# Eight low parts moved to one engine's queue, and the last output tile split in halves

## The chip, the cores and the metric

The kernel runs on one core of one Trainium2 chip. The engines are named as in the profile: PE (TensorE, matmuls; PEld its weight loads), DVE (VectorE), ACT (ScalarE), POOL (GpSimd) and SP (SyncE, which here only issues transfers). The metric is the device time of one execution in microseconds (us). All engines run their own queues in order, and wait for each other through semaphores.

## The reference

One encoder layer, applied with the same weights to 512 prompt tokens and to 256 sample tokens (768 tokens, six tiles of 128, in the kernel), all in float32:

```
h = rmsnorm(x, g_mix);  z = h @ w_in
qa, ka, va, qb, kb, vb, ga, gb = split(z)
ya = axial_gqa(qa, ka, va) @ w_a_out
yb = dilated_attention(qb, kb, vb) @ w_b_out
mixed = sigmoid(ga) * ya + sigmoid(gb) * yb        # 768 x 1024
x = x + mixed @ w_out
x = x + square(relu(rmsnorm(x, g_mlp) @ w_up)) @ w_down
y = rmsnorm(x, g_final)
```

## The kernel before, in words

To multiply in near float32 accuracy, each operand is split in two: a high part (ACT copies it, rounded, into a tile with `_hi` in its name) and a low part, the rest (`_lo`, made by a subtraction on POOL or DVE). Each product is three matmuls: high by high, low by high and high by low (lines 845 to 847).

The weights come through a ring of 16 slots of 128x512 (`ring_whole`). For each chunk of weights SP issues the load, ACT makes `ring_hi` (L1130) and POOL makes `ring_lo` (L794, called a cut here). A chunk can be loaded only when the block of weights that held its slot before is used up. The order of the whole work is one list, `steps`, written by `make_schedule()`; every engine walks this list and takes what is its own, in that order. So the place of an entry in the list sets its place in the queue of its engine.

The change touches two places.

**The hand-over from the mixers to the output projection.** The block `ga1` (gate products) is followed by `ya1` (the second half of branch A's projection, eight units of 12 matmuls with 384 columns) and by `wo0` (the output projection, six units, one for each token tile, each of 8 steps k of three matmuls with 512 columns). After each `ya1` unit DVE does two operations: it multiplies the product by the gate into `mix_part` (L1749), which frees the PSUM bank of the unit, and adds `mix_part` to `mixed` (L1752). The banks alternate, so PE can start a unit only when L1749 of the unit but one before is done. Channels 0 to 3 of `mixed` (`mixed_0`) are complete before `ya1` begins; channel c from 4 to 7 (`mixed_1`) is complete after the `ya1` units 2(c-4) and 2(c-4)+1. For each channel c ACT then makes the high part (`mix_hi`, L1341; called h0 to h7 here) and another engine the low part (`mix_lo`, l0 to l7): POOL l0 to l3 (L806), DVE l4 to l7 (L1820). Each is 128x768. The high parts overwrite `act_hi`, which `ga1` reads, so none starts before `ga1` ends. Unit 0 of `wo0` waits, before its step k, for low part k and for the cut of weight chunk k; the cuts for its steps 4 to 7 stand among the low parts in POOL's queue. The places are written by hand, as a table from the `ya1` unit to the entries behind it; it stands in the diff below.

**The end.** The last tile, number 2 of `FINISHED`'s order `(2, 24)`, gets eight partial sums from PSUM (L1583), of which the last two close its left and its right 512 columns. Then ACT sums the squares of all 1024 columns and takes the root (`norm`: L1169 with its accumulator read, L1171), DVE takes the reciprocal (L1400) and scales by it and by `gain_fin` (L1401), and SP stores the tile (L787). The tile before it, number 5, goes the same way just ahead, and each engine handles the two in order.

Of the kernel before, what the change touches and what calls it, by code (L numbers as in the profile page):

```python
# [20 lines left out]
F32 = mybir.dt.float32  # L21
F32R = mybir.dt.float32r
ALU = mybir.AluOpType
ACT = mybir.ActivationFunctionType
# [119 lines left out]
def make_schedule():  # L144
# [183 lines left out]
        behind["gb0", i + 1] = [("spread", c, seq, g) for g in range(B_GROUPS)]  # L328
    behind["gb0", 3].append(("sum_b", 0))

    for i, cs in {0: ["h0"], 1: ["h1"], 2: ["h4", "h2", "l0", "l1", "l2"], 3: ["h3", "l4", "l3"], 4: ["h5"],
                  5: ["l5"], 6: ["h6"], 7: ["l6", "h7", "l7"]}.items():
        behind["ya1", i] = [({"h": "mix_hi", "l": "mix_lo"}[c[0]], int(c[1])) for c in cs]
    for name in ("ya0", "gb0", "yb0", "gb1", "yb1", "ga1", "ya1"):
        for i in range(8):
# [66 lines left out]
def build(nc, x_prompt, x_sample, w_in, w_a_out, w_b_out, w_out, g_mix, q_gain, k_gain, g_mlp, w_up,  # L402
# [14 lines left out]
    with ExitStack() as ctx:  # L417
# [3 lines left out]
        def sem(name):  # L421
            return ctx.enter_context(nc.semaphore(name))
# [191 lines left out]
        ob_ready = sem("ob_ready")  # L614
        mixed_done = sem("mixed_done")
        mix_hi = sem("mix_hi")
        mix_ready_0 = sem("mix_ready_0")
        mix_ready_1 = sem("mix_ready_1")
        x2_landed = [sem(f"x2_landed{i}") for i in range(TILES)]
        relu_done = sem("relu_done")  # L620
        u_squared = sem("u_squared")
# [93 lines left out]
        def _(sp):  # L715
# [60 lines left out]
            with sp.Fori(1, MLP_STEPS) as i:  # L776
# [3 lines left out]
                for name, early in (("B11", 6), ("B12", 2), ("B22", 0), ("B21", 0)):  # L780
# [1 line left out]
                    if name != "B21":  # L782
                        sp.wait_ge(unit_done, i * 21 + (N_UNITS - early))
                    send(slots_of[name], rows)
            for n, (t, _) in enumerate(FINISHED):
                sp.wait_ge(y_ready, n + 1)
                sp.dma_start(y_rows(t), x2[:, t, :]).then_inc(y_out, 16)  # L787
            sp.wait_ge(y_out, 16 * TILES)


        @block.gpsimd
        def _(pool):
# [4 lines left out]
            for s in steps:  # L797
                if s[0] == "hi":
                    n = s[1]

                    pool.wait_ge(hi_cut, n + 1)
                    cut_lo(n % RING)
                elif s[0] == "mix_lo" and s[1] < 4:
                    c = s[1]
                    pool.wait_ge(mix_hi, mix_order.index(c) + 1)
                    pool.tensor_tensor(act_lo[:, c, :], mixed_0[:, c, :], act_hi[:, c, :].bitcast(F32),  # L806
                                       ALU.subtract).then_inc(mix_ready_0, 1)

            def cut_b(i, name, sums):

# [31 lines left out]
        def _(pe):  # L842
# [11 lines left out]
            def unit(name, i, end):  # L854
# [13 lines left out]
                for k in range(begin, end):  # L868
# [4 lines left out]
                        pe.wait_ge(lo_cut, first_chunk + k + 1)  # L873
                    if name == "wo0" and i == 0:

                        pe.wait_ge(*((mix_ready_0, k + 1) if k < 4 else (mix_ready_1, k - 3)))
                    slot = (first_chunk + k) % RING
                    if token_major:
                        cols = tokens_of(name, i)
# [241 lines left out]
        def _(act):  # L1121
# [46 lines left out]
            def norm(x_ap, junk, n):  # L1168
                act.activation(junk, x_ap, ACT.Square, accum_out=ssq[:, n % 2:n % 2 + 1]).then_inc(squares, 1)  # L1169
                act.wait_ge(squares, n + 1)  # L1170
                act.activation(rms[:, n % 2:n % 2 + 1], ssq[:, n % 2:n % 2 + 1], ACT.Sqrt, scale=1.0 / D,  # L1171
                               bias=eps[:, :]).then_inc(roots, 1)
# [201 lines left out]

            for n, (t, adds) in enumerate(FINISHED):

                act.wait_ge(added, 24 * (MLP_STEPS - 1) + adds)
                if n >= 2:
                    act.wait_ge(y_ready, n - 1)
                junk = (FIRST_SLOT + 2 * (n % 2)) % RING  # L1380
                norm(x2[:, t, :], ring_whole[:, junk:junk + 2, :].rearrange("p a b -> p (a b)"), TILES + n)


        @block.vector
        def _(dve):
# [273 lines left out]
            for s in steps:  # L1659
# [154 lines left out]
                elif kind == "up":  # L1814
                    square_up(0, s[1], True)
                    after_square(0, s[1], True)
                elif kind == "mix_lo" and s[1] >= 4:
                    c = s[1]
                    dve.wait_ge(mix_hi, mix_order.index(c) + 1)
                    dve.tensor_tensor(act_lo[:, c, :], mixed_1[:, c - 4, :], act_hi[:, c, :].bitcast(F32),  # L1820
                                      ALU.subtract).then_inc(mix_ready_1, 1)

            def output(n):
                t = FINISHED[n][0]
# [20 lines left out]
                    if n in (1, 3):  # L1845
                        output(2 * r - 2 + n // 2)
            output(4)
            output(5)


def rope_angles(pos, dim, theta):
# [52 lines left out]
```

## Time and profile before

| | |
|---|---|
| median of 3 runs (lowest to highest) | 1124.66 us (1124.23 to 1126.61) |
| the profiled execution: its time, its span | 1124.3 us, 1122.5 us |
| PE busy | 1095.2 us, 98% of the span |
| DVE, ACT, POOL busy | 623.0 us (55%), 442.7 us (39%), 445.8 us (40%) |
| mean granted TensorE clock | 0.997 of full speed |
| the chain that ended last | PE 91%, DVE 5%, issue 2%, ACT 1% |

The span goes from the first to the last instruction of the profiled execution; the 1.8 us between it and the time of that execution lie outside the trace. PE is busy nearly all the time, so what counts is the few places where it waits, and what comes after its last matmul.

### The profile page before, as it was taken

How to read it: one execution, taken by the hardware profiler on the slowest of the kernel's cores; microseconds unless marked ns; L12 is line 12 of the kernel's file. 1: busy time of each engine (PE TensorE's matmuls, PEld its weight loads, DVE VectorE, ACT ScalarE, POOL GpSimd, SP SyncE). 2: the span in 40 equal slices, each digit the busy share in tenths (PEclk: the TensorE clock that was granted, in tenths of full speed). 3: DMA queues.
4: the chain of work that ended last, by engine and by line, in shares of the span. 5: the costliest groups of instructions: out<-in, count | busy, mean ns of one | idle time of the engine just before them, and what ended most of it. 6: DMA issues, size and time to landing. Idle time of an engine off the chain costs nothing.

```text
span 1122.5 us, 16637 instructions
## 1 busy us (share of the span) xinstructions
PE 1095.2 (98%) x6138; PEld 974.5 (87%) x6138; DVE 623.0 (55%) x1043; ACT 442.7 (39%) x870; POOL 445.8 (40%) x268
## 2 busy tenths in 40 slices
PE   7899999999999999999999989999999999999997
PEld 6787788888889989999889879899898989899995
DVE  6466544555553345124425965757575755657577
ACT  6526555555655213133124423334142423334233
POOL 5322011020112314044422756647374747557360
PEclk9999999999999999999999999999999999999999
DMA  9511020202020302032522011222213021222202
GB/s 302 176 34 43 16 61 1 77 1 76 1 75 4 110 6 94 1 95 75 187 75 75 25 70 58 75 75 75 75 40 105 4 93 56 75 75 75 75 0 112
DMA packets 46180, 77.09 MB, mean 69 GB/s; under 512 B 6704, under 2 KB 17328, under 8 KB 46128
## 3 DMA queue, kind: packets, MB, share of 16 engines
q1 hardware_dynamic: 43760, 72.09, 19.3%
q10 hardware_dynamic: 2368, 4.30, 1.1%
q8 instruction: 34, 0.56, 0.2%
q14 instruction: 18, 0.15, 0.0%
HBM read 73.17 MB, written 3.19 MB: 68 GB/s over the span
## 4 chain that ended last, share of the span: by engine, by line
PE 91%; DVE 5%; issue 2%; ACT 1%; DMA 0%; SPq 0%; DVEq 0%; ACTq 0%
PE unit_ps L845 12%; PE unit_ps L846 11%; PE unit_ps L847 11%; PE score_ps L845 7%; PE score_ps L846 7%; PE score_ps L847 7%; PE out_ps L989 3%; PE unit_ps L1030 3%; PE unit_ps L1032 3%; PE unit_ps L1031 3%; PE turn_ps L965 3%; PE turn_ps L1032 2%; PE turn_ps L1030 2%; PE turn_ps L1031 2%; PE out_ps L1030 2%
## 5 line engine op out<-in xcount | busy, mean ns | idle before, releaser
L794 POOL TENSOR_TENSOR ring_lo<-ring_whole,ring_hi 128x512 fp32r<-128x512 f32 x172 | 225.9, 1342 | 435.2 <-ACT ring_hi L1130 435.1
L845 PE MATMUL score_ps<-act_hi,ring_hi 128*128 128x384 f32 x512 | 171.3, 335 | 0.0
L846 PE MATMUL score_ps<-act_lo,ring_hi 128*128 128x384 f32 x512 | 171.1, 334 | 0.0
L847 PE MATMUL score_ps<-act_hi,ring_lo 128*128 128x384 f32 x512 | 171.0, 334 | 0.0
L845 PE MATMUL unit_ps<-ring_hi,act_hi 128*128 128x512 f32 x336 | 144.0, 429 | 1.1 <-DVE mix_part L1749 1.1
L846 PE MATMUL unit_ps<-ring_lo,act_hi 128*128 128x512 f32 x336 | 132.1, 393 | 0.0
L847 PE MATMUL unit_ps<-ring_hi,act_lo 128*128 128x512 f32 x336 | 132.0, 393 | 0.0
L813 POOL TENSOR_TENSOR ring_lo<-ring_whole,ring_hi 128x1024 fp32r<-128x1024 f32 x32 | 79.7, 2500 | 127.9 <-DVE tx_raw L1528 127.9
L1130 ACT ACTIVATE ring_hi<-ring_whole 128x512 fp32r<-128x512 f32 x172 | 102.9, 626 | 33.6 <-DMA ring_whole<-in_w_in 13.6
L845 PEld LDWEIGHTS score_ps<-act_hi,ring_hi 128*128 128x128 f32 x512 | 96.1, 188 | 0.3
L846 PEld LDWEIGHTS score_ps<-act_lo,ring_hi 128*128 128x128 f32 x512 | 96.1, 188 | 0.3
L847 PEld LDWEIGHTS score_ps<-act_hi,ring_lo 128*128 128x128 f32 x512 | 96.1, 188 | 0.0
L845 PEld LDWEIGHTS unit_ps<-ring_hi,act_hi 128*128 128x128 f32 x336 | 75.2, 224 | 15.9 <-issue 6.2
L820 POOL TENSOR_TENSOR u_lo<-u_raw,u_hi 128x768 fp32r<-128x768 f32 x32 | 66.5, 2090 | 56.5 <-ACT u_hi L1153 55.1
L1583 DVE TENSOR_TENSOR x<-x,unit_ps 128x512 f32<-128x512 f32 x96 | 63.8, 685 | 44.8 <-PE unit_ps L1032 44.8
L845 PE MATMUL unit_ps<-act_hi,ring_hi 128*128 128x384 f32 x256 | 87.0, 340 | 0.3 <-DVE mix_part L1749 0.2
L847 PE MATMUL unit_ps<-act_hi,ring_lo 128*128 128x384 f32 x256 | 85.7, 335 | 0.0
L846 PE MATMUL unit_ps<-act_lo,ring_hi 128*128 128x384 f32 x256 | 85.6, 334 | 0.0
L847 PEld LDWEIGHTS unit_ps<-ring_hi,act_lo 128*128 128x128 f32 x336 | 75.2, 224 | 9.7
L846 PEld LDWEIGHTS unit_ps<-ring_lo,act_hi 128*128 128x128 f32 x336 | 76.1, 226 | 7.8
L1518 DVE SCALAR_TENSOR_TENSOR u_raw<-score_ps,relu 128x384 f32<-128x384 f32 x64 | 35.5, 554 | 76.9 <-ACT relu L1166 76.9
L1144 ACT ACTIVATE ring_hi<-ring_whole 128x1024 fp32r<-128x1024 f32 x32 | 33.8, 1056 | 110.0 <-DMA ring_whole<-in_w_down 106.9
(238 smaller groups left out, 2190.6 us busy)
## 6 DMA issues: line engine op xcount, KB each, us to landing
ring_whole<-in_w_up SPq DMA_DIRECT2D x64, 256.0 KB, 4.5
ring_whole<-in_w_down SPq DMA_DIRECT2D x64, 256.0 KB, 2.9
ring_whole<-in_w_in SPq DMA_DIRECT2D x48, 256.0 KB, 4.7
ring_whole<-in_w_in SPq DMA_DIRECT2D x64, 128.0 KB, 2.9
ring_whole<-in_w_out SPq DMA_DIRECT2D x16, 256.0 KB, 4.1
xT<-in_x_turned SPq DMA_DIRECT2D x16, 192.0 KB, 3.9
x_in<-in_x_prompt SPq DMA_DIRECT2D x4, 512.0 KB, 8.2
ring_whole<-in_w_a_out SPq DMA_DIRECT2D x16, 128.0 KB, 2.8
```

What stands on the lines that cost most here:

```text
L794: pool.tensor_tensor(ring_lo[:, slot, :], ring_whole[:, slot, :], ring_hi[:, slot, :].bitcast(F32), ALU.subtract).then_inc(lo_cut, 1)
L813: pool.tensor_tensor(operand(name, ring_lo, tx_lo), operand(name, ring_whole, tx_raw), operand(name, ring_hi, tx_hi).bitcast(F32), ALU.sub ...
L820: pool.tensor_tensor(u_lo[:, at], u_raw[:, at], u_hi[:, at].bitcast(F32), ALU.subtract).then_inc(u_ready_pool, 1)
L845: pe.matmul(out, sta[0], mov[0], start=first, stop=False)
L846: pe.matmul(out, sta[0], mov[1], start=False, stop=False)
L847: return pe.matmul(out, sta[1], mov[0], start=False, stop=last)
L1030: pe.matmul(out, u[0], hi[:, q, :], start=start and q == 0, stop=False, skip_group_check=True)
L1031: pe.matmul(out, u[0], lo[:, q, :], start=False, stop=False, skip_group_check=True)
L1032: last = pe.matmul(out, u[1], hi[:, q, :], start=False, stop=q == 1, skip_group_check=True)
L1130: act.activation(ring_hi[:, slot, :], ring_whole[:, slot, :], ACT.Copy).then_inc(hi_cut, 1)
L1518: dve.scalar_tensor_tensor(u_raw[:, BLOCK_AT[h, c // 2], c % 2, :], score_ps[v % 2][:, 0:HALF], 0.0, relu[:, v % 2, :], ALU.max, ALU.mult) ...
L1583: dve.tensor_tensor(part, part, bank_of[which][r % 2][:, :], ALU.add if plus else ALU.subtract)\
```

## The change

The table that places the high and the low parts behind the `ya1` units is written anew: the high parts come in the order 0 to 7, and each low part directly behind its high part. POOL makes all eight low parts; DVE makes none of them any more, and one semaphore (`mix_ready`) counts them. At the end, the last tile's squares are summed in two halves of 512 columns, the first as soon as the left half is complete. The mean of the first sum plus EPS becomes the bias of the root (one small ACT operation more). DVE scales the two halves one after the other, and SP stores each by itself.

```diff
-    for i, cs in {0: ["h0"], 1: ["h1"], 2: ["h4", "h2", "l0", "l1", "l2"], 3: ["h3", "l4", "l3"], 4: ["h5"],
-                  5: ["l5"], 6: ["h6"], 7: ["l6", "h7", "l7"]}.items():
+    for i, cs in {0: ["h0", "l0", "h1", "l1"], 1: ["h2", "l2", "h3", "l3"], 2: ["h4", "l4"], 4: ["h5", "l5"],
+                  6: ["h6", "l6"], 7: ["h7", "l7"]}.items():
         behind["ya1", i] = [({"h": "mix_hi", "l": "mix_lo"}[c[0]], int(c[1])) for c in cs]
...
-            for n, (t, _) in enumerate(FINISHED):
+            for n, (t, _) in enumerate(FINISHED[:-1]):
                 sp.wait_ge(y_ready, n + 1)
                 sp.dma_start(y_rows(t), x2[:, t, :]).then_inc(y_out, 16)
-            sp.wait_ge(y_out, 16 * TILES)
+            for j in range(2):
+                t, cols = FINISHED[-1][0], slice(j * COLS, (j + 1) * COLS)
+                sp.wait_ge(y_ready, TILES + j)
+                sp.dma_start(y_rows(t)[:, cols], x2[:, t, cols]).then_inc(y_out, 16)
+            sp.wait_ge(y_out, 16 * (TILES + 1))
...
-                elif s[0] == "mix_lo" and s[1] < 4:
+                elif s[0] == "mix_lo":
                     c = s[1]
                     pool.wait_ge(mix_hi, mix_order.index(c) + 1)
-                    pool.tensor_tensor(act_lo[:, c, :], mixed_0[:, c, :], act_hi[:, c, :].bitcast(F32),
-                                       ALU.subtract).then_inc(mix_ready_0, 1)
+                    pool.tensor_tensor(act_lo[:, c, :], mixed[c // 4][:, c % 4, :], act_hi[:, c, :].bitcast(F32),
+                                       ALU.subtract).then_inc(mix_ready, 1)
...
-                        pe.wait_ge(*((mix_ready_0, k + 1) if k < 4 else (mix_ready_1, k - 3)))
+                        pe.wait_ge(mix_ready, k + 1)
...
-                act.wait_ge(added, 24 * (MLP_STEPS - 1) + adds)
                 if n >= 2:
                     act.wait_ge(y_ready, n - 1)
                 junk = (FIRST_SLOT + 2 * (n % 2)) % RING
+                if n == TILES - 1:
+
+                    for j, total in enumerate((x_eps[:, 0:1], x_ms[:, 0:1])):
+                        act.wait_ge(added, 24 * (MLP_STEPS - 1) + adds - 1 + j)
+                        act.activation(ring_whole[:, junk + j, :], x2[:, t, j * COLS:(j + 1) * COLS], ACT.Square,
+                                       accum_out=total).then_inc(squares, 1)
+                        act.wait_ge(squares, 2 * TILES + 2 * j)
+                        if j == 0:
+                            act.activation(total, total, ACT.Identity, scale=1.0 / D,
+                                           bias=eps[:, :]).then_inc(squares, 1)
+                            act.wait_ge(squares, 2 * TILES + 1)
+                    act.activation(rms[:, n % 2:n % 2 + 1], x_ms[:, 0:1], ACT.Sqrt, scale=1.0 / D,
+                                   bias=x_eps[:, 0:1]).then_inc(roots, 1)
+                    continue
...
-                elif kind == "mix_lo" and s[1] >= 4:
-                    c = s[1]
-                    dve.wait_ge(mix_hi, mix_order.index(c) + 1)
-                    dve.tensor_tensor(act_lo[:, c, :], mixed_1[:, c - 4, :], act_hi[:, c, :].bitcast(F32),
-                                      ALU.subtract).then_inc(mix_ready_1, 1)
...
-            output(5)
+            t, n = FINISHED[-1][0], TILES - 1
+            dve.wait_ge(roots, TILES + n + 1)
+            link(dve.reciprocal(rms[:, n % 2:n % 2 + 1], rms[:, n % 2:n % 2 + 1]))
+            for j in range(2):
+                half = x2[:, t, j * COLS:(j + 1) * COLS]
+                dve.scalar_tensor_tensor(half, half, rms[:, n % 2:n % 2 + 1], gain_fin[:, j * COLS:(j + 1) * COLS],
+                                         ALU.mult, ALU.mult).then_inc(y_ready, 1)
```

What this makes of the queues is seen in the built programs. First POOL's queue around `ya1` before the change, from the cuts of all earlier weights to those behind the last low part (`ring_lo` is a cut, `act_lo` a low part; `mixed_0` holds channels 0 to 3, `mixed_1` channels 4 to 7):

```order
L794 TENSOR_TENSOR ring_lo<-ring_whole,ring_hi 128x512 [waits hi_cut] x97
L806 TENSOR_TENSOR act_lo<-mixed_0,act_hi 128x768 [waits mix_hi] x3
L794 TENSOR_TENSOR ring_lo<-ring_whole,ring_hi 128x512 [waits hi_cut]
L806 TENSOR_TENSOR act_lo<-mixed_0,act_hi 128x768 [waits mix_hi]
L794 TENSOR_TENSOR ring_lo<-ring_whole,ring_hi 128x512 [waits hi_cut] x10
```

And the same stretch of POOL's queue after the change:

```order
L797 TENSOR_TENSOR ring_lo<-ring_whole,ring_hi 128x512 [waits hi_cut] x96
L809 TENSOR_TENSOR act_lo<-mixed_0,act_hi 128x768 [waits mix_hi] x4
L797 TENSOR_TENSOR ring_lo<-ring_whole,ring_hi 128x512 [waits hi_cut]
L809 TENSOR_TENSOR act_lo<-mixed_1,act_hi 128x768 [waits mix_hi]
L797 TENSOR_TENSOR ring_lo<-ring_whole,ring_hi 128x512 [waits hi_cut] x2
L809 TENSOR_TENSOR act_lo<-mixed_1,act_hi 128x768 [waits mix_hi]
L797 TENSOR_TENSOR ring_lo<-ring_whole,ring_hi 128x512 [waits hi_cut] x2
L809 TENSOR_TENSOR act_lo<-mixed_1,act_hi 128x768 [waits mix_hi]
L797 TENSOR_TENSOR ring_lo<-ring_whole,ring_hi 128x512 [waits hi_cut]
L809 TENSOR_TENSOR act_lo<-mixed_1,act_hi 128x768 [waits mix_hi]
L797 TENSOR_TENSOR ring_lo<-ring_whole,ring_hi 128x512 [waits hi_cut] x6
```

The same six cuts (of weight chunks 96 to 101, of which 96 to 99 are those for the steps 4 to 7 of `wo0`) stand between the first entry and the last low part; before, one was ahead of the low parts, one among them and four behind. The last low part, l7, now has six cuts and seven low parts ahead of it.

DVE's queue in the second half of `ya1` before the change, from the add of unit 3 to the first add of `wo0`:

```order
L1752 TENSOR_TENSOR mixed<-mixed,mix_part 128x384 [waits unit_free1]
L1820 TENSOR_TENSOR act_lo<-mixed,act_hi 128x768 [waits mix_hi]
L1749 SCALAR_TENSOR_TENSOR mix_part<-gate,unit_ps 128x384 [waits unit_done,gate_ready]
L1752 TENSOR_TENSOR mixed<-mixed,mix_part 128x384 [waits unit_free0]
L1749 SCALAR_TENSOR_TENSOR mix_part<-gate,unit_ps 128x384 [waits unit_done,gate_ready]
L1752 TENSOR_TENSOR mixed<-mixed,mix_part 128x384 [waits unit_free1]
L1820 TENSOR_TENSOR act_lo<-mixed,act_hi 128x768 [waits mix_hi]
```

After the change the L1820 rows are gone, and the pairs of L1749 and L1752 follow each other without anything between them.

At the end of ACT's queue these four stand for the last tile after the change (two rows, L1169 and L1171, before):

```order
L1387 ACTIVATE ring_whole,x_eps<-x 128x512 [waits added,y_ready]
L1391 ACTIVATE x_eps<-x_eps,eps 128x1 [waits squares]
L1387 ACTIVATE ring_whole,x_ms<-x 128x512 [waits added,squares]
L1394 ACTIVATE rms<-x_ms,x_eps 128x1 [waits squares]
```

They stand behind the whole of tile 5's norm, as the one operation did before.

## Rows read from the trace of the kernel before

**Rows 1.** The page's head and section 1: busy time, share, instructions.

```profile
span 1122.5 us, 16637 instructions
PE 1095.2 (98%) x6138; PEld 974.5 (87%) x6138; DVE 623.0 (55%) x1043; ACT 442.7 (39%) x870; POOL 445.8 (40%) x268
```

**Rows 2.** Timeline of PE: start us, us, what, [idle before <-releaser].

```profile
518.09 0.34 PE L845 MATMUL unit_ps<-oTa_hi,ring_hi 128*128 128x384 f32 x1
...
530.59 0.34 PE L847 MATMUL unit_ps<-oTa_hi,ring_lo 128*128 128x384 f32 x1
531.83 0.45 PE L845 MATMUL unit_ps<-oTa_hi,ring_hi 128*128 128x384 f32 x1 [0.91 <-DVE mix_part L1749]
...
537.48 0.50 PE L845 MATMUL unit_ps<-ring_hi,act_hi 128*128 128x512 f32 x1 [1.14 <-DVE mix_part L1749]
...
538.28 0.40 PE L845 MATMUL unit_ps<-ring_hi,act_hi 128*128 128x512 f32 x1
...
542.37 0.39 PE L845 MATMUL unit_ps<-ring_hi,act_hi 128*128 128x512 f32 x1
```

**Rows 3.** Timeline of DVE in the same stretch.

```profile
520.47 0.55 DVE L1749 SCALAR_TENSOR_TENSOR mix_part<-gate,unit_ps 128x384 f32<-128x384 f32 x1 [1.63 <-PE unit_ps L847]
521.06 0.56 DVE L1752 TENSOR_TENSOR mixed<-mixed,mix_part 128x384 f32<-128x384 f32 x1
...
523.17 1.90 DVE L1752 TENSOR_TENSOR mixed<-mixed,mix_part 128x384 f32<-128x384 f32 x1
...
529.26 2.05 DVE L1820 TENSOR_TENSOR act_lo<-mixed,act_hi 128x768 fp32r<-128x768 f32 x1
...
540.00 1.95 DVE L1820 TENSOR_TENSOR act_lo<-mixed,act_hi 128x768 fp32r<-128x768 f32 x2
```

**Rows 4.** Timeline of POOL in the same stretch, some rows merged (x2).

```profile
521.56 1.29 POOL L794 TENSOR_TENSOR ring_lo<-ring_whole,ring_hi 128x512 fp32r<-128x512 f32 x1 [28.14 <-ACT ring_hi L1130]
522.81 1.85 POOL L806 TENSOR_TENSOR act_lo<-mixed,act_hi 128x768 fp32r<-128x768 f32 x1
...
526.76 2.16 POOL L806 TENSOR_TENSOR act_lo<-mixed,act_hi 128x768 fp32r<-128x768 f32 x1
528.88 1.62 POOL L794 TENSOR_TENSOR ring_lo<-ring_whole,ring_hi 128x512 fp32r<-128x512 f32 x1
...
532.97 6.69 POOL L794 TENSOR_TENSOR ring_lo<-ring_whole,ring_hi 128x512 fp32r<-128x512 f32 x4
```

**Rows 5.** Timeline of ACT at the start of `ya1`: h0 and h1, merged.

```profile
519.31 1.57 ACT L1341 ACTIVATE act_hi<-mixed 128x768 fp32r<-128x768 f32 x2
```

**Rows 6.** Timeline of the last 7 us: ACT, DVE and SP's queue.

```profile
1115.79 0.29 ACT L1171 ACTIVATE rms<-ssq,eps 128x1 f32<-128x1 f32 x1
...
1116.51 1.06 ACT L1169 ACTIVATE ring_whole<-x 128x1024 f32<-128x1024 f32 x1 [0.43 <-DVE x L1583]
...
1117.69 0.29 ACT L1171 ACTIVATE rms<-ssq,eps 128x1 f32<-128x1 f32 x1
...
1118.22 1.28 DVE L1401 SCALAR_TENSOR_TENSOR x<-x,rms,gain_fin 128x1024 f32<-128x1024 f32 x1
1119.53 0.33 SPq L787 DMA_DIRECT2D y_prompt<-x  x1
```

**Rows 7.** The page's section 5: busy us, mean ns | idle before.

```profile
L1130 ACT ACTIVATE ring_hi<-ring_whole 128x512 fp32r<-128x512 f32 x172 | 102.9, 626 | 33.6 <-DMA ring_whole<-in_w_in 13.6
L1583 DVE TENSOR_TENSOR x<-x,unit_ps 128x512 f32<-128x512 f32 x96 | 63.8, 685 | 44.8 <-PE unit_ps L1032 44.8
```

**Rows 8.** Transfers issued, whole span: KB each, median us to landing.

```profile
y_prompt<-x SPq DMA_DIRECT2D x4, 512.0 KB, 2.6
stats_scratch<-rope_qc ACTq DMA_DIRECT2D x1, 32.0 KB, 1.5
```

**Rows 9.** Timeline of PE at its second longest wait.

```profile
648.29 0.47 PE L1030 MATMUL turn_ps<-tx_hi,u_hi 128*128 128x512 f32 x1 [3.53 <-DVE u_lo L1564]
```

**Rows 10.** Busy time by stretch: PE, PEld, DVE, ACT, POOL, then granted clock.

```profile
648.00:652.00 4.00, 3.67 (x9) 2.49 (x10) 3.33 (x6) 3.35 (x6) 2.35 (x2) 0.60 0.45 172
```

More of the change, by code:

```diff
@@ L616, in build @@
         mix_hi = sem("mix_hi")
-        mix_ready_0 = sem("mix_ready_0")
-        mix_ready_1 = sem("mix_ready_1")
+        mix_ready = sem("mix_ready")
         x2_landed = [sem(f"x2_landed{i}") for i in range(TILES)]
@@ L1380, in _ @@
                 junk = (FIRST_SLOT + 2 * (n % 2)) % RING
+                if n == TILES - 1:
[11 more added lines that the diff above has]
+                    continue
+                act.wait_ge(added, 24 * (MLP_STEPS - 1) + adds)
                 norm(x2[:, t, :], ring_whole[:, junk:junk + 2, :].rearrange("p a b -> p (a b)"), TILES + n)
```

## The prediction, made before the changed kernel ran

> **What bounds the kernel now.** I read the page's head and busy shares first: PE is busy 98% of a span of 1122.5 us [rows 1], so a change can only act where PE waits, or behind PE's last matmul. PE's waits come next, and around this change there are two. In `ya1` PE starts unit 0 at 518.09 and reaches the last of the 72 matmuls of units 0 to 5 at 530.59 [rows 2]: 12.50 us for 71 steps, 0.176 us a matmul, 2.11 us a unit. At this pace unit 6 would start at 530.75 and `wo0` at 518.09 + 8 x 2.11 = 534.97. They start at 531.83 and 537.48, both released by L1749 on DVE [rows 2]. So the stretch costs PE 2.51 us.
>
> DVE's timeline says why. Its add L1752 takes 0.56 us while POOL is idle and 1.90 us while POOL works [rows 3]: it waits for POOL's running operation to end. Then l4 takes 2.05 us from 529.26 [rows 3], and L1749 of unit 4, which unit 6 of PE needs, stands behind it; l5 does the same to unit 6 and `wo0`. At the end l6 and l7 are done at 540.00 + 1.95 = 541.95 [rows 3], and step 7 of `wo0`'s first unit starts at 542.37 [rows 2], in PE's own pace: (542.37 - 538.28) / 6 = 0.68 us a step. The low parts are just in time. POOL ends its four last cuts in `ya1` at 532.97 + 6.69 = 539.66 [rows 4], and none of them holds PE up.
>
> **The low parts, taken off DVE.** Without l4 and l5 DVE has for each unit L1749 (0.55 us, not lengthened by POOL) and an add that waits for one POOL operation. With POOL's contended steps of 1.6 to 2.1 us this keeps up with PE's 2.11. The step of unit n stands at 520.47 [rows 3] + 2.11 n, so that of unit 6 is over at 533.7, ahead of 534.97. Both waits go, and `wo0` starts at 534.97: a gain of 2.51 us, if nothing else holds it. Its step k would start at 534.97 + 0.68 k, step 5 at 538.4, step 6 at 539.1, step 7 at 539.7.
>
> **The low parts, put on POOL.** l0 can follow h0, which ACT starts at 519.31 [rows 5]; with 0.84 us for it and a hand-over of 0.1 us, l0 starts at 520.24. Up to l7 POOL has eight low parts and six cuts, and all later ones stand behind the earlier. Prices from [rows 4]: a cut takes 1.29 us, and the next operation starts 1.25 us after it; a low part alone takes 1.85 us, so 1.81 us from start to start. When an add of DVE is waiting, it goes first: the low part at 526.76 then takes 2.12 us to the next start, the cut at 528.88 takes 1.62 us, 1.58 us to the next. So an add costs POOL 0.32 us. This can be checked on the whole stretch: from 522.81 to 539.66 POOL does four low parts and five cuts, 13.5 us by the uncontended steps, and takes 16.85; six adds at 0.32 make 1.9, and the other 1.4 fall to l4 and l5 on DVE, 0.7 each. That sum leaves nothing over.
>
> Now the queue after the change. Work: 8 x 1.81 + 6 x 1.25 = 22.0 us. Each of the eight adds meets a busy POOL: 8 x 0.32 = 2.6 us. POOL never waits for its input: channel 4 is complete at 524.7, h4 at 525.6, and l4's turn comes at 530.0; channel 7 is complete at 537.5, h7 at 538.4, l7's turn at 543.0. The ends by this count: l4 532.1, l5 537.2, l6 541.7, l7 520.24 + 24.6 = 544.8. PE needs l4 at 537.7 and l5 at 538.4 and has them. It needs l6 at 539.1 and waits 2.7 us; one step later it needs l7 and waits 2.4 us more. Step 7 starts at 544.9. A step after a wait takes 0.80 us (537.48 to 538.28 [rows 2]), so unit 1 starts at 545.70, against 542.37 + 0.68 = 543.05 before: **2.65 us later**. In short, the change removes 2.5 us of waits for DVE and puts 5.1 us for POOL in their place.
>
> Bounds: were the adds to cost POOL nothing, l7 would end at 542.2 and unit 1 start about when it does now (+0.0). Were each of them to cost a full 0.56 us, l7 would end at 546.7, +4.6. I take 0.32 because it comes from the same pair of operations in this very stretch.
>
> There is a published rule for that price. The Trainium skill (SBUF — State Buffer, section "A bandwidth-pool intuition that's wrong (but worth ruling out)") says that the loser of the port shared by VectorE and GpSimd stays blocked until the other's end plus about 115 ns. By it an add would cost POOL up to 0.56 + 0.115 = 0.68 us, an estimate, and the sum would be 8 x 0.36 = 2.9 us higher. The trace bears out the blocking of DVE, but not this size for POOL.
>
> Nothing later takes the 2.65 us back or adds to them. The six cuts behind l7 (7.5 us) end at about 552.4, as now, and `wo1`, which needs the next of them, starts behind six units of 5.5 us, not before 567. The loads of x on ACT's queue wait for channel 7 and start 2.5 us earlier. What follows is paced by PE.
>
> **The end.** Before, the last add is followed by the Square at 1116.51, the root at 1117.69, the scaling at 1118.22 (1.28 us) and the transfer at 1119.53 [rows 6]. The half Square has no free time to move into: ACT is busy with tile 5's root up to 1115.79 + 0.29 = 1116.08 [rows 6], although the left half is complete before. From there: an ACT operation of 512 columns takes 0.63 us against the 1.06 of the whole [rows 6, 7], so a half from its start to the next one takes 1.18 - 0.43 = 0.75 us; two halves and an operation of one column between them (0.32 with its wait) put the root at 1117.92, 0.23 us later than before. The scaling in two halves of at most 0.69 us [rows 7] is 0.1 us longer, so the last transfer is issued at 1119.86, 0.33 us later. It has 256 KB instead of 512 KB. A store of 512 KB lands after 2.6 us and one of 32 KB after 1.5 us [rows 8]; in between by size that is 2.0 us, 0.6 less. Sum: -0.3 us (+0.3 if the half lands no faster, -0.8 if it lands like the small one). The half of it that was meant to be hidden is not hidden.
>
> **Sum.** +2.65 - 0.3 = +2.35 us on the profiled execution, whose span is 1122.5 us and whose time is 1124.3 us, 0.4 us under the median of the runs. From the median of 1124.66: 1127.0 us. That is 0.21% more; 0.2% (2.25 us) is about what a measurement of this kernel can tell from no change, so the forecast lies on that line.
>
> **The rivals.**
>
> A, as summed up, PE at full clock throughout: 1126.4 to 1127.7, 1127.0 the likeliest. Chance 0.46.
>
> B, the same, and PE's clock falls behind the two waits. For: of 5.8 us PE works 0.7. In this trace a wait of 3.53 us before 648.29 [rows 9], shortly behind another of 1.4 us, is followed by a granted clock of 0.60 over 4 us with 9 matmuls in them [rows 10]; that is the lower level, 1.2 GHz, most of the time, and costs 0.4 x 4 = 1.6 us. Against: each single wait here is shorter (2.7 and 2.4), and the waits of about 1.1 us in `ya1` did not lower it. Time: 1127.0 + 1.6 = 1128.6, up to 1129.5. Chance 0.24. The Trainium skill (TensorE: Matmul & The Clock Gate, section "HAM oscillation — how this bites in real kernels") tells of the same pattern, short bursts of matmuls between waits that let the gate throttle; the rows at 648 agree.
>
> C, POOL's queue gets to l7 sooner, because adds find it between two operations or ACT hands over faster: l7 between 542.2 and 544. Then unit 1 moves by 0 to 1.8 us, and with the end the time is 1124.4 to 1126.2. For: DVE would work less beside POOL. Against: the check above, which leaves no slack in the price. Chance 0.20.
>
> D, faster: POOL is never late, the 2.5 us of waits for DVE are simply gained. It decides at l7's end: before 540.5 for a gain that shows, before 539.7 for all of it. That gives 1124.66 - 2.5 - 0.3 = 1121.9. For this the 14 operations would have to take 19.5 us instead of 24.6, less than the 22.0 of their uncontended steps. Only a start long before 519.31, or cuts that are not in the queue there, could do it; I see neither. Chance 0.07.
>
> E, POOL's operations blocked for the whole of every add and more: 1127.0 + 2.9 = 1129.9. The rows of this stretch speak against it. Chance 0.03.
>
> **How the numbers follow.** Slower by over 0.2% (over 1126.91): B, E and a little over half of A, 0.24 + 0.03 + 0.26 = 0.53. Within 0.2%: the rest of A and C, 0.20 + 0.20 = 0.40. Faster: D, 0.07. Range: A and B whole and the upper half of C, 1125.0 to 1129.3; under it lie D and the lower part of C (0.14), over it E and the edge of B (0.05).
>
> **What would show it.** In the profile after: `wo0` starts close to 535.0 without a wait for L1749; PE waits twice in its first unit, at steps 6 and 7, released by POOL's low part, 2.7 and 2.4 us; POOL works without a gap from 520.2 to about 552; DVE has no low part in the stretch. At the end the root 0.2 us and the last store 0.3 us later from the last add, and the store landing in about 2.0 us. The prediction is wrong if PE's step 7 starts before 543.5, if steps 4 or 5 wait too, if the cuts and not the low parts release PE, or if the clock falls there.

## The result, and the profile after

| | before | changed |
|---|---|---|
| median of 6 runs each (lowest to highest) | 1124.39 us (1124.15 to 1126.61) | 1129.82 us (1127.72 to 1130.39) |
| ratio, 95% interval | | 1.0041 (1.0031 to 1.0052) |
| the profiled execution: time, span | 1124.3 us, 1122.5 us | 1127.72 us, 1125.9 us |

The kernel became slower by 0.41%, 4.6 us by the ratio. The forecast was 1127.0 us, 0.21% more, with 1125.0 to 1129.3 as its range: the direction was right, the size too small. By the ratio the time is 1124.66 x 1.0041 = 1129.3 us, at the very edge of that range; the median of the six runs, 1129.82 us, lies over it. Timed again later beside its extra-matmul version (`e9_after_timed`, below) it stood at 1128.8 us against 1125.06, a ratio of 1.0031 (1.0019 to 1.0043). The profiled execution is the fastest of the six; what the others have more is told below.

The head of the page of the changed kernel, to be read against [rows 1]:

```profile
span 1125.9 us, 16643 instructions
PE 1096.8 (97%) x6138; PEld 975.7 (87%) x6138; DVE 617.8 (55%) x1040; ACT 442.8 (39%) x873; POOL 452.1 (40%) x272
```

DVE has four instructions fewer and one more (1043 to 1040) and is busy for 5.2 us less; POOL has four more (268 to 272) and is busy for 6.3 us more. PE has the same 6138 matmuls but is busy for 1.6 us longer, though it waits more. More busy time for the same work is the first hint of a slower clock.

POOL's timeline through the hand-over, against [rows 4] (start us, us; merged rows have the number of operations behind the x):

```profile
520.37 8.24 POOL L809 TENSOR_TENSOR act_lo<-mixed,act_hi 128x768 fp32r<-128x768 f32 x4 [26.80 <-ACT act_hi L1344]
528.57 1.62 POOL L797 TENSOR_TENSOR ring_lo<-ring_whole,ring_hi 128x512 fp32r<-128x512 f32 x1
530.16 2.17 POOL L809 TENSOR_TENSOR act_lo<-mixed,act_hi 128x768 fp32r<-128x768 f32 x1
532.28 2.88 POOL L797 TENSOR_TENSOR ring_lo<-ring_whole,ring_hi 128x512 fp32r<-128x512 f32 x2
535.12 2.16 POOL L809 TENSOR_TENSOR act_lo<-mixed,act_hi 128x768 fp32r<-128x768 f32 x1
537.24 2.84 POOL L797 TENSOR_TENSOR ring_lo<-ring_whole,ring_hi 128x512 fp32r<-128x512 f32 x2
540.04 1.80 POOL L809 TENSOR_TENSOR act_lo<-mixed,act_hi 128x768 fp32r<-128x768 f32 x1
541.80 1.28 POOL L797 TENSOR_TENSOR ring_lo<-ring_whole,ring_hi 128x512 fp32r<-128x512 f32 x1
543.04 1.82 POOL L809 TENSOR_TENSOR act_lo<-mixed,act_hi 128x768 fp32r<-128x768 f32 x1
544.82 7.49 POOL L797 TENSOR_TENSOR ring_lo<-ring_whole,ring_hi 128x512 fp32r<-128x512 f32 x6
```

No row but the first has an idle time: POOL works without a gap from 520.37 to 552.3. The 14 operations up to l7 take 543.04 + 1.82 - 520.37 = 24.5 us; the forecast was 24.6. PE's timeline in the first unit of `wo0`, of which these are the first matmul, the last before the waits, and those behind them:

```profile
535.15 0.39 PE L848 MATMUL unit_ps<-ring_hi,act_hi 128*128 128x512 f32 x1
...
539.02 0.39 PE L850 MATMUL unit_ps<-ring_hi,act_lo 128*128 128x512 f32 x1
541.99 0.76 PE L848 MATMUL unit_ps<-ring_hi,act_hi 128*128 128x512 f32 x1 [2.58 <-POOL act_lo L809]
542.55 0.63 PE L849 MATMUL unit_ps<-ring_lo,act_hi 128*128 128x512 f32 x1
542.98 0.63 PE L850 MATMUL unit_ps<-ring_hi,act_lo 128*128 128x512 f32 x1
545.01 0.77 PE L848 MATMUL unit_ps<-ring_hi,act_hi 128*128 128x512 f32 x1 [1.40 <-POOL act_lo L809]
```

The two waits for `mix_part` of [rows 2] are gone, and `wo0` starts at 535.15 instead of 537.48. In their place stand two waits for POOL's low parts 6 and 7. And the matmuls behind the first wait take 0.63 us, not 0.39: PE's clock is at its lower level. The busy time by stretch shows from when, and for how long (the column behind the five engines is the granted clock):

```profile
541.00:542.00 1.00, 0.01 (x1) 0.04 (x1) 0.00 (x0) 0.00 (x0) 1.00 (x2) 0.75 1.00 340
541.00:545.00 4.00, 1.62 (x3) 0.85 (x4) 0.00 (x0) 2.57 (x5) 4.00 (x4) 0.56 0.97 368
545.00:549.00 4.00, 3.99 (x11) 3.19 (x12) 0.69 (x1) 0.66 (x2) 4.00 (x4) 0.58 1.03 420
549.00:553.00 4.00, 4.00 (x19) 3.31 (x18) 0.00 (x0) 0.00 (x0) 3.31 (x3) 1.00 0.54 186
```

In the first row the clock is at its upper level for half of the microsecond: it fell at 541.5, while PE was still in its first wait, which had begun at 539.4. It came back at 548.3. PE is busy from 545 to 549 and gets 11 matmuls done; from 549 to 553, at full clock, 19.

The end of the trace, against [rows 6]:

```profile
1119.47 0.69 DVE L1600 TENSOR_TENSOR x<-x,turn_ps 128x512 f32<-128x512 f32 x1 [0.61 <-PE turn_ps L1035]
1119.54 0.29 ACT L1174 ACTIVATE rms<-ssq,eps 128x1 f32<-128x1 f32 x1
1119.74 0.61 ACT L1387 ACTIVATE ring_whole<-x 128x512 f32<-128x512 f32 x1
1120.48 0.29 ACT L1391 ACTIVATE x_eps<-x_eps,eps 128x1 f32<-128x1 f32 x1
1120.81 0.63 ACT L1387 ACTIVATE ring_whole<-x 128x512 f32<-128x512 f32 x1
1121.56 0.29 ACT L1394 ACTIVATE rms<-x_ms,x_eps 128x1 f32<-128x1 f32 x1
1122.09 1.42 DVE L1865 SCALAR_TENSOR_TENSOR x<-x,rms,gain_fin 128x512 f32<-128x512 f32 x2
1123.53 0.33 SPq L790 DMA_DIRECT2D y_prompt<-x  x1
```

From the start of the last add to the end of the span it is 1125.9 - 1119.47 = 6.43 us; before, that add started at 1115.79 in its trace, so 1122.5 - 1115.79 = 6.71. The first half's Square starts right behind tile 5's root and not before it.

**A yardstick.** Traces of these kernels, which are the same up to the hand-over, reach h0 anywhere from 519.05 to 520.42 us, and behind `wo0` they differ again: from the first transpose to the last add it is 528.57 us in one and 531.78 in another. To compare traces, take the stretch S from the start of h0 on ACT to PE's first transpose for the MLP's norm. Nothing else of the change lies in it, and it holds both the hand-over and all of `wo0`. Before the change it runs from 519.31 [rows 5] to this row of the same trace:

```profile
586.58 1.03 PE L1069 MATMUL turn_ps<-ident,xn 128*128 128x128 f32 x8
```

so S = 67.27 us. After it, from 519.47 to

```profile
590.90 1.03 PE L1072 MATMUL turn_ps<-ident,xn 128*128 128x128 f32 x8
```

it is 71.43: 4.16 us more, where the forecast has 2.65.

### The profile page after: what moved, and what is told of

Same layout as the page of the kernel before. It is cut to its first block, busy times and chain, and to the rows that moved or that the text cites. A ratio compares the mean times of both kernels' runs of the same rounds, so it can differ in the third digit from the quotient of the medians.

```text
span 1125.9 us, 16643 instructions
## 1 busy us (share of the span) xinstructions
PE 1096.8 (97%) x6138; PEld 975.7 (87%) x6138; DVE 617.8 (55%) x1040; ACT 442.8 (39%) x873; POOL 452.1 (40%) x272
## 4 chain that ended last, share of the span: by engine, by line
PE 90%; DVE 4%; POOL 2%; issue 2%; ACT 1%; DMA 0%; DVEq 0%; SPq 0%; ACTq 0%
PE unit_ps L848 12%; PE unit_ps L850 11%; PE unit_ps L849 11%; PE score_ps L848 7%; PE score_ps L850 7%; PE score_ps L849 7%; PE out_ps L992 3%; PE unit_ps L1033 3%; PE turn_ps L968 3%; PE unit_ps L1035 3%; PE unit_ps L1034 3%; PE out_ps L1033 2%; PE out_ps L1035 2%; PE out_ps L1034 2%; PE turn_ps L1034 2%; PE turn_ps L1035 2%
## 5 line engine op out<-in xcount | busy, mean ns | idle before, releaser
L816 POOL TENSOR_TENSOR tx_lo<-tx_raw,tx_hi 128x1024 fp32r<-128x1024 f32 x24 | 66.6, 2775 | 25.7 <-DVE tx_raw L1549 15.3
```

What stands on the lines that cost most here:

```text
L816: pool.tensor_tensor(operand(name, ring_lo, tx_lo), operand(name, ring_whole, tx_raw), operand(name, ring_hi, tx_hi).bitcast(F32), ALU.sub ...
```

## The experiments

**Theory.** POOL's queue delays PE by 2.65 us, as forecast, and the clock that falls at the two new waits costs the rest. **Rivals.** The rest comes from further waits, or from the halves at the end; or low parts come late on whichever engine makes them. The eleven runs, with S and the time beside the kernel before on the same chip:

| kernel | h0, first transpose | S, against before | median us, before | ratio (95%) |
|---|---|---|---|---|
| e1_again | 519.05, 591.41 | 72.36, +5.09 | 1129.48 (one run), 1124.63 | |
| e2_warm | 520.21, 590.09 | 69.88, +2.61 | 1126.60, 1124.63 | 1.0016 (1.0007 to 1.0026) |
| e3_tail_only | 519.37, 586.64 | 67.27, 0.00 | 1124.38, 1124.63 | 0.9996 (0.9987 to 1.0005) |
| e4_cuts_behind | 519.07, 588.01 | 68.94, +1.67 | 1125.49, 1124.63 | 1.0008 (0.9999 to 1.0017) |
| e5_two_back | 519.89, 586.49 | 66.60, -0.67 | 1123.45, 1124.88 | 0.9991 (0.9982 to 1.0000) |
| e6_two_back_cuts | 520.42, 585.93 | 65.51, -1.76 | 1122.41, 1124.88 | 0.9977 (0.9968 to 0.9986) |
| e7_dve_four | 519.86, 586.82 | 66.96, -0.31 | 1124.23, 1124.88 | 0.9997 (0.9988 to 1.0006) |
| e8_one_more | 519.74, 593.37 | 73.63, +6.36 | 1130.76, 1124.88 | 1.0045 (1.0031 to 1.0058) |
| e9_after_timed | 520.27, 592.63 | 72.36, +5.09 | 1128.80, 1125.06 | 1.0031 (1.0019 to 1.0043) |
| e10_warm_again | 519.39, 589.32 | 69.93, +2.66 | 1127.28, 1125.06 | 1.0017 (1.0008 to 1.0026) |
| e11_best_fill | 520.32, 585.85 | 65.53, -1.74 | 1121.80, 1125.06 | 0.9969 (0.9958 to 0.9980) |

### The same kernel once more: e1_again and e9_after_timed

No edit.

> The changed kernel once more, nothing edited, for a second profile. Five of its six runs took 1129.8 to 1130.4 us, the profiled one 1127.7. Theory 1 (clock): in the profiled run PE's clock fell behind the new waits at 542 but not behind the old wait of 3.5 us at 652; in the others it falls at both, or stays low for longer. If this run takes about 1130, its profile shows the lower clock at 542 and once more later, or longer than the 6.6 us of the first profile. Theory 2 (a further wait): some wait of PE of about 2 us that the first profile lacks, at full clock.

> The changed kernel, nothing edited, timed once more beside the next two on one chip. Theory 1 (clock): 1129.8 us, with a profile in which the clock falls at 542 and, in most runs, at 652. Its time minus that of e10_warm_again is the price of the fall at 542: 3 us. Theory 2: the difference seen between them before came from different chips; under 1 us here.

Both profiles show the clock low at the new waits and a second time at PE's old wait of 3.5 us in the MLP's first step. The busy time by stretch of e9_after_timed:

```profile
541.00:545.00 4.00, 0.94 (x3) 0.48 (x3) 0.00 (x0) 1.90 (x4) 4.00 (x3) 0.91 0.98 373
545.00:549.00 4.00, 3.19 (x8) 2.55 (x9) 0.69 (x1) 1.33 (x3) 4.00 (x4) 0.50 1.03 420
...
653.00:657.00 4.00, 2.71 (x7) 2.04 (x8) 3.63 (x6) 2.36 (x4) 1.35 (x1) 0.56 0.71 258
657.00:661.00 4.00, 4.00 (x12) 3.16 (x12) 1.37 (x2) 3.38 (x7) 4.00 (x4) 0.58 0.00 0
```

In the first profile the clock fell in the first wait (541.5) and was low for 6.8 us. PE's one step between the waits ran at the low clock and ended later, but PE had to wait for l7 in any case. Only the low time behind the second wait counts, 548.3 - 545.0 = 3.3 us, and the fall cost 4.16 - 2.65 = 1.5 us. Here the clock fell in the second wait, at 544.3 (at 543.2 in e1_again), again for 6.8 us. Of that 5.3 us (5.5 in e1_again) lie behind the wait, and the fall cost 5.09 - 2.65 = 2.4 us in both. At the old wait the clock stayed up in the first profile (granted clock 1.00 from 645 to 661) and fell here and in e1_again, for 6.8 us. So the same kernel differs from run to run by where the clock falls; this explains the 2 us between the profiled execution and the other five, as far as two more profiles can.

### PE kept busy through the waits: e2_warm and e10_warm_again

```diff
                     if name == "wo0" and i == 0:
-
+                        for _ in range({6: 10, 7: 8}.get(k, 0)):
+                            pe.matmul(score_ps[0][:, :], act_hi[:, 0, 0:P], ring_hi[:, first_chunk % RING, :],
+                                      start=True, stop=True)
                         pe.wait_ge(mix_ready, k + 1)
```

> The changed kernel with 18 extra matmuls of 512 columns in the first unit of the output projection, into a bank that nobody reads: 10 ahead of the wait for low part 6, 8 ahead of that for low part 7. By 0.228 us each they fill 2.3 and 1.8 us of the two waits and delay nothing. Theory 1 (the waits cost 2.65 us, and the clock that falls behind them costs the rest, about 3 us): the clock stays at its upper level there, low part 7 still ends at 544.9, the time is 1124.4 + 2.65 - 0.3 = 1126.8 us. Theory 2 (the clock is not the cause of the rest): 1129.8 us as before, or more.

> The kernel of e2_warm once more (the changed kernel with 18 extra matmuls that keep PE busy while it waits for low parts 6 and 7), on the same chip as e9_after_timed. Theory 1: 1126.7 us, 3 us under it. Theory 2: within 1 us of it.

PE's timeline in e10_warm_again (L879 are the extra matmuls):

```profile
539.17 2.43 PE L879 MATMUL score_ps<-ring_hi,act_hi 128*128 128x512 f32 x10
541.88 0.50 PE L848 MATMUL unit_ps<-ring_hi,act_hi 128*128 128x512 f32 x1 [0.28 <-POOL act_lo L809]
542.22 0.39 PE L849 MATMUL unit_ps<-ring_lo,act_hi 128*128 128x512 f32 x1
...
542.69 1.99 PE L879 MATMUL score_ps<-ring_hi,act_hi 128*128 128x512 f32 x8
544.94 0.50 PE L848 MATMUL unit_ps<-ring_hi,act_hi 128*128 128x512 f32 x1 [0.26 <-POOL act_lo L809]
```

and its busy time behind them:

```profile
545.00:549.00 4.00, 4.00 (x18) 3.27 (x19) 0.69 (x1) 0.85 (x2) 4.00 (x4) 1.00 1.05 422
```

PE still goes on with its real work at 544.94, as POOL's queue has it, but now at 0.39 us a matmul and full clock. S is 69.88 and 69.93, 2.61 and 2.66 us over the kernel before. This is the forecast's 2.65 measured by itself. With 18 matmuls more the kernel is faster: on the same chip by 1.5 us (1128.80 against 1127.28; the intervals of the two ratios overlap), against the first six runs of the changed kernel by 3.2 us. In S it is 1.5 us shorter than the first profile and 2.4 shorter than e9_after_timed. So S agrees with the first theory, while the time on the same chip, 1.5 us, lies between the numbers of the two: half of the 3 us expected. Part of what is missing lies behind S: in the profile of e10_warm_again the clock fell behind the old wait (652.5 to 659.3), and PE waited twice more for DVE's adds, 0.84 us at 653.56 and 0.64 us at 719.51. That profile is of the slowest of its eleven runs. By the mean granted clock of each run, two of the eleven had next to no low clock (0.998; 1126.28 and 1126.58 us) and nine some (0.994 to 0.996; 1126.63 to 1129.36 us).

### The end alone: e3_tail_only

The table of the high and low parts as before the change, and low parts 4 to 7 on DVE; the end as changed.

> Only the second part of the change: the last tile in halves; the low parts and their order as in the kernel before (4 to 7 on VectorE). Theory 1: 0.3 us less than the kernel before, 1124.1 us; from the last add to the end 6.4 us instead of 6.7; the two waits for mix_part in the hand-over are back. Theory 2 (the halves cost something, which the rest of the rise comes from): 1125 us or more.

S is 67.27, as before, to the hundredth: the yardstick repeats. From the last add (1117.35) to the end of the span (1123.8) it takes 6.45 us, 0.26 less than before. The time, 1124.38 against 1124.63, cannot tell this from nothing. The halves are not where the rise comes from.

### Fewer and more cuts ahead of the low parts: e4_cuts_behind and e8_one_more

In the loop that places the cuts among the units of `ya1`:

```diff
-            unit(name, i, 8, cut=2 if name != "ya1" else int(i > 1))
+            unit(name, i, 8, cut=2 if name != "ya1" else int(1 < i < 6))                                        # e4
+            unit(name, i, 8, cut=2 if name != "ya1" else (1 if 1 < i < 6 else 2 if i == 6 else 1 if i == 7 else 0))  # e8
```

> The changed kernel with the cuts of weight chunks 100 and 101, which nobody needs for another 30 us, moved behind the last low part in the queues of ScalarE and GpSimd. Theory 1 (GpSimd's queue sets PE's start): low part 6 ends at 540.6 and low part 7 at 542.4 instead of 541.8 and 544.9; PE waits 1.4 and 1.1 us, unit 1 starts at 543.3, within 0.3 us of the kernel before; without a fall of the clock 1124.3 us, with one 1126. Theory 2 (the low parts themselves are slow, or PE waits for something else): less than 1 us of difference to the changed kernel, 1129 us.

> The changed kernel with one more cut (of chunk 102, needed much later) ahead of the last low part in GpSimd's queue, and the cut of 101 ahead of low part 6. Theory 1: GpSimd's queue is 1.25 us longer: low part 6 ends at 543.1, 7 at 546.1; PE's work behind them is 1.25 us later than in the changed kernel, and the clock falls there in every run: 1131 us. Theory 2 (GpSimd has slack or PE is bound by something else): as the changed kernel, 1129.8.

POOL and PE in e8_one_more:

```profile
537.48 4.06 POOL L797 TENSOR_TENSOR ring_lo<-ring_whole,ring_hi 128x512 fp32r<-128x512 f32 x3
541.50 1.80 POOL L809 TENSOR_TENSOR act_lo<-mixed,act_hi 128x768 fp32r<-128x768 f32 x1
543.27 1.28 POOL L797 TENSOR_TENSOR ring_lo<-ring_whole,ring_hi 128x512 fp32r<-128x512 f32 x1
544.50 1.80 POOL L809 TENSOR_TENSOR act_lo<-mixed,act_hi 128x768 fp32r<-128x768 f32 x1
```

```profile
543.45 0.77 PE L848 MATMUL unit_ps<-ring_hi,act_hi 128*128 128x512 f32 x1 [3.77 <-POOL act_lo L809]
546.46 0.77 PE L848 MATMUL unit_ps<-ring_hi,act_hi 128*128 128x512 f32 x1 [1.39 <-POOL act_lo L809]
```

The wait for l6 grew from 2.58 to 3.77 us, by the one cut put ahead. S is 6.36 us over before: 2.65 + 1.25 for the queue, and 2.46 for the clock. With two cuts fewer, PE waits 1.32 and 0.86 us, and unit 1 starts 24.05 us after h0, against 543.05 - 519.31 = 23.74 before: 0.31 us later, expected 0.25. Even so the clock fell, here just behind the second wait, and was low from 542.6 to 546.0; S is 1.67 us over before, 1.36 of it for the clock:

```profile
540.32 0.47 PE L848 MATMUL unit_ps<-ring_hi,act_hi 128*128 128x512 f32 x1 [1.32 <-POOL act_lo L809]
542.10 0.47 PE L848 MATMUL unit_ps<-ring_hi,act_hi 128*128 128x512 f32 x1 [0.86 <-POOL act_lo L809]
```

```profile
542.00:543.00 1.00, 0.90 (x3) 0.79 (x4) 0.00 (x0) 0.41 (x1) 0.00 (x0) 0.78 0.88 315
```

So both directions follow the length of POOL's queue, cut by cut.

### Low parts 6 and 7 back on DVE: e5_two_back and e6_two_back_cuts

```diff
-                  6: ["h6", "l6"], 7: ["h7", "l7"]}.items():
+                  6: ["h6"], 7: ["h7", "l6", "l7"]}.items():
...
+        mix_ready_dve = sem("mix_ready_dve")
+        DVE_LOWS = (6, 7)
...
-                elif s[0] == "mix_lo":
+                elif s[0] == "mix_lo" and s[1] not in DVE_LOWS:
...
+                elif kind == "mix_lo" and s[1] in DVE_LOWS:
```

In the first of the three parts the queues are placed; the second is POOL's, the third DVE's, whose low parts PE awaits through a semaphore of their own. e6_two_back_cuts has the cut places of e4_cuts_behind besides.

> The changed kernel with low parts 6 and 7 given back to VectorE, behind its operations for unit 7; 0 to 5 stay on GpSimd, all cuts stay where they are. Theory 1 (GpSimd's queue is the cause, and the early low parts on GpSimd are a gain): no wait for mix_part, low part 6 ends at about 539.6 and 7 at about 541.7 since each waits for a running cut; PE waits 0.5 and 1.4 us in unit 0, unit 1 starts at 542.5, 0.5 us before that of the kernel before; no fall of the clock there; with the shorter end 0.8 us under the kernel before, 1123.8. Theory 2 (low parts at the end are late on either engine): 1124.6 or more.

> As e5_two_back, and the cuts of chunks 100 and 101 behind the low parts as in e4_cuts_behind, so that GpSimd is idle while VectorE makes low parts 6 and 7. Theory 1: low part 6 ends at 539.7, 7 at 540.6; PE waits 0.5 and 0.3 us; unit 1 starts at 541.5, 1.6 us before that of the kernel before; in all 1.9 us less than it, 1122.7. Theory 2 (VectorE's low parts are held up by something other than GpSimd's cuts): as e5_two_back.

DVE and PE in e6_two_back_cuts:

```profile
536.98 1.62 DVE L1772 TENSOR_TENSOR mixed<-mixed,mix_part 128x384 f32<-128x384 f32 x1
538.53 2.92 DVE L1840 TENSOR_TENSOR act_lo<-mixed,act_hi 128x768 fp32r<-128x768 f32 x2
```

```profile
536.10 0.39 PE L850 MATMUL unit_ps<-ring_hi,act_hi 128*128 128x512 f32 x1
...
540.73 0.47 PE L850 MATMUL unit_ps<-ring_hi,act_hi 128*128 128x512 f32 x1 [0.37 <-DVE act_lo L1840]
541.60 0.47 PE L850 MATMUL unit_ps<-ring_hi,act_hi 128*128 128x512 f32 x1
```

Now the gain of the early start of `wo0` is kept: both low parts are done at 541.45, PE waits 0.37 us, and the clock stays up there. S is 1.76 us under before (expected 1.6), and the whole kernel is faster than the kernel before, 0.9977 (0.9968 to 0.9986). With the cuts left ahead (e5) S is 0.67 us under before (expected 0.5). There PE waits 0.37 and 1.02 us, and the clock stays up. The interval of e5's ratio ends at 1.0000, so its time cannot tell the gain from nothing.

### The new order, the old engines: e7_dve_four

The changed kernel, with `s[1] >= 4` on DVE again at the places of the new table.

> The changed kernel with low parts 4 to 7 given back to VectorE, at the places of the new table (4 behind unit 2, 5 behind unit 4, 6 behind unit 6): only the order of the high parts and the early low parts 0 to 3 are new, the engines are those of the kernel before. Theory 1 (low parts 4 and 5 among VectorE's unit work make PE's waits before, and moving them off is what removes these): PE waits again for mix_part, twice, 2 to 3 us in all, and not for low parts; about 1124.3 us. Theory 2 (the waits for mix_part are gone by the new order alone): no such wait, 1122 to 1123 us.

PE waits for `mix_part` again:

```profile
530.33 0.44 PE L850 MATMUL unit_ps<-oTa_hi,ring_hi 128*128 128x384 f32 x1 [0.97 <-DVE mix_part L1769]
535.44 0.44 PE L850 MATMUL unit_ps<-oTa_hi,ring_hi 128*128 128x384 f32 x1 [0.61 <-DVE mix_part L1769]
```

Its `wo0` starts at 537.65, 17.79 us after h0 (18.17 before, 15.68 after). So 2.1 of the 2.5 us come back when l4 and l5 go back between DVE's unit operations, and the new order is worth the other 0.4. The two waits add up to 1.6 us, less than the 2 to 3 expected. By S the kernel is 0.31 us under before, which the time does not resolve.

### The old wait filled too: e11_best_fill

```diff
                 at, name, which, start = PRODUCTS[n]
+                if isinstance(i, int) and i == 0 and r == 0 and n == 1:
+                    for _ in range(14):
+                        pe.matmul(out_ps[1][:, :], u_hi[:, A11, 0, 0:P], operand("B11", ring_hi, tx_hi)[:, 0, :],
+                                  start=True, stop=True, skip_group_check=True)
```

> The kernel of e6_two_back_cuts (low parts 6 and 7 on VectorE, two cuts behind them) with 14 extra matmuls of 512 columns in the MLP's first step, ahead of PE's wait of 3.5 us for u_lo: 3.2 us of the wait is filled, into a bank that nobody reads before it is written anew. Theory 1 (the old wait lowers the clock too, in most runs, and this costs 1 to 2 us): 1121.0 us, against 1122.4 for e6_two_back_cuts, and no lower clock at 646 to 656 in the profile. Theory 2 (what the clock costs there is hidden by the waits behind it): as e6_two_back_cuts, 1122.4.

```profile
643.85 3.41 PE L1021 MATMUL out_ps<-ring_hi,u_hi 128*128 128x512 f32 x14
647.58 0.47 PE L1040 MATMUL turn_ps<-tx_hi,u_hi 128*128 128x512 f32 x1 [0.32 <-DVE u_lo L1588]
```

The granted clock is 1.00 throughout from 645 to 661, and the mean over the span 0.999. The kernel is the fastest of all, 0.9969 (0.9958 to 0.9980), 1121.80 us. Against e6_two_back_cuts that is 0.6 us by the medians and 0.9 by the ratios, where 1.4 was expected. The two were timed on two chips and the intervals overlap, so the runs do not show that filling this wait pays, only that the clock stayed up in the profile. In S the two agree (65.51, 65.53), as they must.

## Why the prediction was right, and where it was too small

- **The waits removed.** Forecast: `wo0` starts 2.51 us earlier and PE no longer waits for L1749. Measured 535.15 - 519.47 = 15.68 us after h0, against 537.48 - 519.31 = 18.17: 2.49. e7_dve_four shows by what.
- **The price of a DVE add for POOL, 0.32 us, and no gap in its queue.** l1 to l5 take 2.16 to 2.18 us, the cuts behind an add 1.61 and 1.62, the others 1.27 to 1.29, l6 and l7 alone 1.80 and 1.82. l7 was to end 24.6 us after l0's start, and ended after 24.5. The Trainium skill's rule on the shared port (SBUF — State Buffer, section "A bandwidth-pool intuition that's wrong (but worth ruling out)"), by which an add would have cost 0.36 us more, an estimate, is not borne out on POOL's side. The page gives its figure for another case, a transfer issued from GpSimd beside a copy on VectorE. On DVE's side the blocking is there: its adds take 0.94 to 1.69 us here, 0.56 before when POOL was idle.
- **The waits added.** Steps 6 and 7, released by low parts 6 and 7, 2.65 us net. The waits were forecast as 2.7 and 2.4 us; the profile of e9_after_timed has 2.58 and 2.08, the first one 2.58 and 1.40, since its step between them ran at the low clock. e2_warm and e10_warm_again measured 2.61 and 2.66 with the clock held up; e4 and e8 show the slope.
- **The end.** Root 0.23 us later, last store 0.33 later, the store of 256 KB 0.6 sooner, -0.3 in all. Measured against the last add: root 1121.56 - 1119.47 = 2.09 against 1.90, last store 4.06 against 3.74, landing 2.0 against 2.6, in all -0.28, and -0.26 in e3_tail_only.
- **The step that failed: PE's clock.** The forecast took case A, "PE at full clock throughout", with 0.46, and its range for it ended at 1127.7. It gave case B, the fall behind the two waits, 0.24 and a price of 1.6 us, "1128.6, up to 1129.5". B is what came. "If the clock falls there" stands among the prediction's own signs of being wrong. The clock fell in all four profiles with these waits (the changed kernel three times, e8 once), and cost 1.5, 2.4, 2.4 and 2.5 us. It fell in e4 too, where the waits were 1.32 and 0.86 us, and cost 1.4.
- **Why B was held unlikely.** The argument was that each wait alone was shorter than the one at 648. The traces contradict it twice. In two of the four profiles (the first one, and e8) the clock was down before the first wait ended, in the first one after 2.1 us of it, and no second wait was needed. In the other two and in e4 it fell later, in or just behind the second wait; between the waits PE had worked 0.9 us. The forecast had 0.7, and in the first profile, at the low clock, it was 1.6. The length of a wait does not settle it either way: the old wait of 3.5 us left the clock up in two profiles of twelve (the changed kernel's first one, and e5). What decides where in a run the clock falls is not shown by these runs.
- **Why B's price was too small.** It was taken from the place at 648, where the clock was low for 3.4 us (648.8 to 652.2). Here it was low for 6.8 (10.2 in e8). What counts of it is the part in which PE works behind the second wait: 3.3 us cost 1.5 in the first profile, 5.3 to 5.5 us cost 2.4 and 2.5 in e1, e9 and e8, and 3.4 us cost 1.4 in e4. The Trainium skill (TensorE: Matmul & The Clock Gate, section "HAM oscillation — how this bites in real kernels") tells of short bursts of matmuls between waits of about 3 to 5 us. The changed kernel's waits were shorter, none over 2.6 us, and its granted clock fell all the same, to 0.56 and 0.58 over the two stretches of 4 us at them.
- **The sum, put right.** 2.65 + 2.1 (the mean of 1.5, 2.4 and 2.4) - 0.28 = 4.5 us; the ratios give 4.6 and, later, 3.5. The waits and the end were forecast within 0.1 us by their mechanisms. That the time stayed within the range is owed to case B having been counted in it.

What stays open: why the six runs of the first series stand at 5.4 us over their kernel before by the medians and those of the second at 3.7. The three profiles differ by 0.9 us in S and by 1.2 us from the first transpose to the last add (528.57 and 529.8), with the clock up or low at the old wait, which covers 2 us and goes in this direction. Each run's mean granted clock is on record, and the times go with it. In e9_after_timed three runs at 0.994 took 1127.87 to 1128.25 us and three at 0.992 or 0.993 took 1129.35 to 1130.66; in the first series four at 0.992 or 0.993 took 1129.80 to 1130.39, and two at 0.994 took 1127.72 and 1129.76. So the first series had four of its six runs in the longer group and the second three, and a median of six moves from one group to the other by that. How much of the 1.7 us this explains is not shown.

## What to carry to other kernels

Before work is moved from a busy engine to a less busy one, write out the receiving queue up to the moment the result is needed, with everything that stands ahead of it: POOL was busy 40% of the span, and had no free time in the 25 us that counted. Split the work by due time and not by kind: the four early low parts and the two in the middle belonged on POOL, the last two on DVE, which is idle just then. And where a change gives PE new waits of one to three microseconds, reckon with a fall of its clock even if each is shorter than the wait that lowered it elsewhere in the trace, and price the fall by how long PE works at the lower level behind its last wait. Here a few matmuls without a use, put into the waits, kept the clock up; moving the two last low parts back and two cuts behind them was better, since it left one wait of 0.37 us.

## What the runs showed of the hardware

- PE's clock fell to 1.2 GHz within a single wait, 2.1 us after its last matmul (the changed kernel's first profile, at 541.5; e8_one_more alike, at 541.8). It also fell behind waits of 1.32 and 0.86 us with 0.9 us of work between them (e4_cuts_behind, granted clock 0.5 from 543 to 545). It did not fall behind 0.37 and 1.02 us (e5_two_back), nor behind those of 0.91 and 1.14 us that stand 5.6 us apart in the kernel before.
- The same kernel on the same data had the clock low from 541.5 to 548.3 and not at the old wait in one profile, and at both places in two others. The old wait of 3.5 us lowered the clock in ten of the twelve profiles that have it unfilled, for 3.4 us in two of them and for 6.8 us in eight. In four of the thirteen profiles there was a fall at 46 to 47 us, behind a wait of 1.95 us near the start that is in all of them.
- Extra matmuls made the kernel faster: 18 of them by 1.5 us on one chip (1128.80 to 1127.28 us by the medians, intervals overlapping), and in S by 1.5 to 2.5 us.
- DVE and POOL side by side: POOL lost 0.31 to 0.33 us to each add of DVE that was waiting at the start of its operation, less than the add's 0.56 us.
